# Where four gate pieces stand in a weight stream of a transformer block

**Trace summary.** The page is one execution under the profiler, slowest core; times in us unless marked ns, Lnnn a source line. Parts: engine busy times, 40 slices in busy tenths (PEclk is TensorE's granted clock), DMA queues, the critical chain, the costliest instruction groups (busy, mean ns, idle before and its releaser), DMA issues.

```text
span 239.6 us, 3261 instructions; the slowest of 8 cores (236.0 to 239.6 us)
## 1 busy us (share of the span) xinstructions
PE 212.1 (88%) x1198; PEld 172.2 (72%) x1198; DVE 185.1 (77%) x285; ACT 126.3 (53%) x212; POOL 29.9 (12%) x54
## 2 busy tenths in 40 slices
PE   7649999989988898599999989999999879699980
PEld 7438889369976888377466868887888557489980
DVE  3673676585969997937759999999999879888942
ACT  2036330134473536106659996775867378577802
POOL 5000000012028885000100000000000000000031
PEclk9999999979999999799999999999999979888885
DMA  6999999999999999999999999999999999999202
GB/s 166 311 325 319 358 331 346 328 348 344 334 357 334 345 329 304 335 336 346 316 349 336 350 332 350 339 338 346 334 351 320 310 349 328 339 342 339 86 0 88
DMA packets 11262, 74.52 MB, mean 311 GB/s; under 512 B 1255, under 2 KB 1383, under 8 KB 2670
## 3 DMA queue, kind: packets, MB, share of 16 engines
q1 hardware_dynamic: 11102, 74.05, 91.7%
q10 hardware_dynamic: 144, 0.26, 0.3%
HBM read 73.78 MB, written 0.52 MB: 310 GB/s over the span
## 4 chain that ended last, share of the span: by engine, by line
PE 38%; DVE 27%; DMA 24%; SPq 4%; ACT 4%; issue 2%; DVEq 0%; ACTq 0%
DMA RING<-in_stream 24%; DVE RINGLO L896 13%; PE PS L1324 7%; PE PS L1375 7%; PE PS L1251 6%; DVE RING L790 3%; PE PS L1114 3%; DVE SUMG L795 3%; SPq L296 3%; PE PS L1387 3%; PE PS L1105 2%; PE PS L1016 2%; DVE NEGM L844 1%; ACT PR L498 1%; SPq L304 1%
## 5 line engine op out<-in xcount | busy, mean ns | idle before, releaser
L896 DVE TENSOR_TENSOR RINGLO<-RING,RINGHI 128x1024 fp32r<-128x1024 f32 (+1 forms) x68 | 77.8, 1189 | 6.8 <-ACT RINGHI L558 6.8
L558 ACT ACTIVATE RINGHI<-RING 128x1024 fp32r<-128x1024 f32 (+1 forms) x68 | 65.9, 1028 | 20.9 <-DMA RING<-in_stream 19.4
L1324 PE MATMUL PS<-RINGLO,H2THI 128*128 128x512 f32 x80 | 32.1, 401 | 1.3 <-DVE RINGLO L896 1.3
L1324 PE MATMUL PS<-RINGHI,H2TLO 128*128 128x512 f32 x80 | 31.3, 391 | 0.0
L1324 PE MATMUL PS<-RINGHI,H2THI 128*128 128x512 f32 x80 | 31.2, 390 | 0.0
L1062 PE MATMUL PS<-WKVS,XT 128*128 128x192 f32 x128 | 23.6, 333 | 1.9 <-DMA XT<-in_x_t 1.9
L1062 PEld LDWEIGHTS PS<-WKVS,XT 128*128 128x128 f32 x128 | 20.5, 190 | 5.6 <-issue 2.9
L1375 PE MATMUL PS<-RINGLO,ATHI 128*128 128x256 f32 (+1 forms) x50 | 18.2, 364 | 3.7 <-DVE RINGLO L896 2.0
L795 DVE SCALAR_TENSOR_TENSOR SUMG<-RING,CS,SUMG 128x1024 f32<-128x1024 f32 x16 | 20.5, 1282 | 0.5
L1324 PEld LDWEIGHTS PS<-RINGLO,H2THI 128*128 128x128 f32 x80 | 15.0, 188 | 4.9 <-issue 1.7
L1375 PE MATMUL PS<-RINGHI,ATLO 128*128 128x256 f32 (+1 forms) x50 | 18.1, 362 | 0.0
(11 more groups left out here) (246 smaller groups left out, 377.8 us busy)
## 6 DMA issues: line engine op xcount, KB each, us to landing
RING<-in_stream SPq DMA_DIRECT2D x58, 1024.0 KB, 17.1
XT<-in_x_t SPq DMA_DIRECT2D x4, 1024.0 KB, 19.5
WPI<-in_w_pin SPq DMA_DIRECT2D x2, 1024.0 KB, 15.5
WO<-in_w_o SPq DMA_DIRECT2D x2, 1024.0 KB, 19.1
WQ<-in_w_q SPq DMA_DIRECT2D x1, 1024.0 KB, 34.9
WKV<-in_w_kv SPq DMA_DIRECT2D x1, 768.0 KB, 9.3
WUQ<-in_w_uq SPq DMA_DIRECT2D x1, 768.0 KB, 16.9
RING<-in_stream SPq DMA_DIRECT2D x1, 512.0 KB, 19.2
```

What stands on the lines that cost most here:

```text
L558: act.activation(RINGHI[:, n % HI_SLOTS, cols], RING[:, PIECE[FFN[n]] % SLOTS, cols], ACT.Copy).then_inc(S["w_hi"], 1)
L896: dve.tensor_tensor(RINGLO[:, slot, cols], RING[:, slot, cols], RINGHI[:, n % HI_SLOTS, cols].bitcast(F32), ALU.subtract).then_inc(S["w_lo ...
L1324: ins = pe.matmul(PS[:, GU_BANK[j % 3], :], H2T[a][:, 4 * kh + k], w[b][:, k], start=(kh == 0 and k == 0 and z == 0), stop=(kh == 1 and k ...
```

**Starting point.**

| | before |
|---|---|
| time, median of 3 runs | 243.51 us (241.27 to 253.77) |
| time of the profiled execution | 241.43 us |
| its span, slowest core (core 4) | 239.6 us |
| spans of the eight cores | 236.0 to 239.6 us |
| TensorE busy | 212.1 us (88%) |
| VectorE busy | 185.1 us (77%) |
| ScalarE busy | 126.3 us (53%) |
| stream's queue | 74.05 MB, 91.7% of the DMA engines' time |
| granted TensorE clock, core 4, mean | 0.946 |

**Task.**

```python
c_act = jax.nn.silu(c)
mod = (c_act @ w_ada[l] + b_ada[l])[:, None, :]
sh1, sc1, gt1, sh2, sc2, gt2 = jnp.split(mod, N_MOD, axis=-1)
...
x = x + gt1 * mix
h = rmsnorm(x, g_ffn[l]) * (1.0 + sc2) + sh2
ff = (jax.nn.silu(h @ w_gate[l]) * (h @ w_up[l])) @ w_down[l]
x = x + gt2 * ff
return rmsnorm(x, g_final)
```

**Patch.** The four pieces of the second gate stood behind 6, 14 and 22 gate-and-up pieces and behind the fourth down piece. Now they stand behind 4, 10, 16 and 22 gate-and-up pieces, and the 11 down pieces follow one another. VectorE's sums stand behind column groups 0, 3, 6 and 9 instead of 0, 4, 8 and 10. The high and low parts of the sums, the gate's four matmuls, the two copies and the first half's residual stand one or two pieces sooner in their engines' programs.

```diff
--- before.py
+++ after.py
@@ -69,7 +69,7 @@
 GU = [("gu", i) for i in range(2 * NCH)]
 DOWN = [("down", i) for i in range(FT // 2)]
 STREAM = MODS[SC1] + MODS[SH1] + MODS[SC2] + MODS[GT1_] + [("wo", q) for q in WO_ORDER[:2]] + MODS[SH2]
-STREAM += GU[:6] + MODS[GT2_][:1] + GU[6:14] + MODS[GT2_][1:2] + GU[14:] + MODS[GT2_][2:3] + DOWN[:4] + MODS[GT2_][3:] + DOWN[4:]
+STREAM += GU[:4] + MODS[GT2_][:1] + GU[4:10] + MODS[GT2_][1:2] + GU[10:16] + MODS[GT2_][2:3] + GU[16:22] + MODS[GT2_][3:] + DOWN
 PIECE = {p: i for i, p in enumerate(STREAM)}
 
 READER = ["dve" if k == "ada" and i // 4 in (SC2, GT1_, GT2_) else "pe" for k, i in STREAM]
@@ -637,10 +637,10 @@
         a_turned(NCH - 1)
         act.activation(STD[:, 1:2], ONES[:, 0:1], ACT.Sqrt)
         for n in range(2 * NCH + 4, len(FFN)):
-            if n == 2 * NCH + 5:
+            if n == 2 * NCH + 4:
                 gate_high(1)
-            if n >= LAST - 1:
-                gate_out(2 + n - (LAST - 1), GT2[:, half(n - (LAST - 1))])
+            if n in (LAST - 3, LAST - 2):
+                gate_out(2 + n - (LAST - 3), GT2[:, half(n - (LAST - 3))])
             w_hi(n)
         squares(1)
         deviation(1)
@@ -972,18 +972,18 @@
             if j >= 1:
                 a_lo(j - 1)
             w_lo(2 * j + 5)
-            if j in (0, 4, 8, 10):
+            if j in (0, 3, 6, 9):
                 mod_sums(2)
         a_lo(NCH - 1)
         for n in range(2 * NCH + 4, len(FFN)):
             w_lo(n)
-            if n == LAST - 2:
+            if n == LAST - 3:
                 dve.wait_ge(S["down_done"], 1)
                 dve.wait_ge(S["gate_out"], 3)
                 then(dve.tensor_tensor(GATED[:, half(0)], DOWN_OUT[0], GT2[:, half(0)], ALU.mult))
-            if n == LAST - 1:
+            if n == LAST - 2:
                 dve.tensor_tensor(XO[:, half(0)], X[:, half(0)], GATED[:, half(0)], ALU.add).then_inc(S["xo_ready"], 1)
-            if n == 2 * NCH + 5:
+            if n == 2 * NCH + 4:
                 gate_low(1)
 
 
@@ -1360,7 +1360,7 @@
             hf, f = divmod(b, FT)
             if b == 4:
                 turn_a(NCH - 1)
-            if b == 24:
+            if b == 20:
                 gate(1, 0)
                 gate(1, 1)
             n, quarter = 2 * NCH + b // 4, b % 4
```

**Predicted.** Weight stream and TensorE were taken to limit in turns, TensorE ending the run. Later landing (3.1 us) and gate sums (2.60 us), less the 2.05 us pause, moved the end 3.3 us, half at full clock: 246.0 us, range 242.5 to 249.5.

**Outcome.** Slower: a run takes 2.1% more time than it did.

The changed kernel is slower: 248.89 us (median of 5 runs, 247.96 to 255.63) against 242.99 us (median of 5, 241.27 to 253.77); the ratio is 1.0206, with a 95% interval of 1.0128 to 1.0284. In a later set of runs the ratio was 1.0172 (1.0113 to 1.0231).

A forecast was written before the change was run, and what follows sets the result against it.

The forecast's parts named there:

- What moves: In the weight stream: third and fourth gate pieces move; the last gate-and-up piece and first four down pieces land 3.1 us later.
- The late product: On VectorE: the product closing the last activation columns comes at 203.7 us instead of 197.99 us (3.1 + 2.6 us).
- The pause: On TensorE, turning the last activation columns ahead of the second down piece: about 2.5 us idle.
- the slow spell: On TensorE at the first down piece: the same spell as before, where the granted clock was 0.51.
- The start of the fifth down piece: On TensorE: starts near 212.6 us instead of 209.26 us, the 2.05 us pause ahead of it gone; end moves 3.3 us.
- Half the loss for a core at full clock: A core at full clock waited later before the change, so half of the 3.3 us was taken for it.
- The clock to the end: On TensorE: extra idle time keeps the clock at full speed to the end, so the late start is worked off.
- The strongest way to no loss: The case that extra idle time keeps the clock full to the end and the time stays at 243 us.
- The copies and the residual off the path: The copies and the residual, one piece sooner, lie off the path that sets the end; no size given.

**Why the prediction was right or wrong.**

The main cause of the loss: VectorE makes the last activation product too late, behind the low parts of two down pieces that land one place later, and behind the sums of the fourth gate piece. The product came at 203.48 us on a core whose stream ran as foreseen, 197.99 us before, and TensorE paused 3.7 to 4.4 us for it on the eight cores. With this product and the silu that it reads put ahead of the down pieces, in the changed kernel, the ratio fell on one chip from 1.0172 to 1.0052, and the median span of the cores with a mean granted clock of 0.95 or more from 241.7 to 239.1 us (before: 237.6 us), with all weights in the changed order. Moving only the sums behind the product did not help (1.0199): the pause for the product fell to 0.9 to 1.6 us, but the sums then held up ScalarE ahead of the fifth down piece, and TensorE waited 2.9 to 4.1 us there. With the fourth gate piece back behind the fourth down piece, and the three others early, the ratio was 1.0051, so most of the loss hangs on the fourth.

**Direction and range: right.** About 1% slower was forecast, 246.0 us within 242.5 to 249.5 us; measured were 248.89 us, 2.06% slower. The loss was forecast at half its size, and the range held it with 0.6 us to spare, so the hit owes something to the width of the range.

**What moves: incomplete.** The forecast named the third and fourth gate pieces, the last gate-and-up piece and the first four down pieces. By the order of the stream all four gate pieces stand earlier, and the last six gate-and-up pieces, not one, come a place later. The first down piece, from which the sum starts, was rightly put one place later.

**The late product: right.** It was put at 203.7 us, from one landing place (3.1 us) and two sums (2.60 us); it came at 203.48 us. The Trainium skill, "PSUM — Partial Sum Buffer", section "Engine vs sequencer instructions", says that the queues of ScalarE and VectorE are strictly first in, first out. The trace agrees: what the product reads was there at 199.55 us, and it began 3.9 us later, behind a low part and two sums.

**The pause: too small.** About 2.5 us was forecast, from the assumption that TensorE pauses ahead of the first down piece as before and goes through it in the slow spell. It did begin the piece where it was forecast (196.84 us against 197.0 us), but without a pause on that core, and was through it at full clock near 199.8 us, in 3.0 us; before, the slowest core had taken 4.6 us for it, from 193.72 to 198.3 us. That is the missing 1.6 us of the pause of 4.13 us. The pause ahead of the piece does not decide it: four of the eight cores paused 1.6 to 2.1 us there, and these too went through the piece in 3.0 us. The slow spell (0.50, the lower of the two levels, 1.2 GHz) came behind the long pause instead. It was counted as spent before the last turn; most of it stood behind the turn, in work that sets the end. With the pause filled by idle matmuls the clock stayed at 1.00 there on six cores; the other two were at 0.81.

**The start of the fifth down piece: 212.6 us forecast, 214.04 us on core 1, 215.88 us on core 0.** This is the term that was mis-sized. On core 1 the turn came when forecast, and the 1.4 us are about what the spell behind it costs; on core 0 the first down piece also began 1.1 us later than forecast. Two cores at full clock in their last 20 us give the account, each from one profile and from different sets of runs: the last turn moved from 198.71 us (core 1, before) to 203.60 us (core 3, changed), 4.9 us; from the turn to the last matmul TensorE took 33.3 us before, with 3.3 us of pauses in it, and 31.9 us after, with none, so 1.9 us more work time. The spell is enough for that: behind the turn of core 3, ten matmuls in a row began 0.43 us apart instead of 0.23 us, an estimate of 2 us. 4.9 + 1.9 - 3.3 = 3.5 us, and the last matmuls end at 232.0 us and 235.5 us.

**Half the loss for a core at full clock: wrong.** Such a core lost the 3.5 us above, and by the medians of cores with a mean clock of 0.95 or more, on one chip, 4.1 us (237.6 to 241.7 us), not half of 3.3 us. The slowest core of each profile, at 0.81 in the tail, lost more, not 3.3 us: it ended its matmuls at 232.94 us before (core 4) and at 240.09 us after (core 7). Its last turn moved from 198.46 to 205.72 us, 7.3 us. The first down piece's high part began there at 196.13 us instead of 191.30 us, 4.8 us later where 3.1 us was forecast; no run shows why the weights of this core landed that late. From the turn to the last matmul it took 34.5 us before, with a pause of 2.05 us in it, and 34.4 us after, with none: the slower work of the spell took the place of the pause that could have taken up a delay, and the delay of the turn went to the end whole.

**The clock to the end: no help.** The strongest way to no loss was that extra idle time keeps the clock full. In the profile of before two of eight cores were at 0.81 in the tail, in the two profiles of the changed kernel eight and four. But the kernel with the sums moved behind the product lost about as much (1.0199) and had all eight cores at 1.00 from 222 us to the end of the matmuls in its profile, so 0.81 is not what the change costs by itself, and whether the change makes it more frequent stays open.

**The copies and the residual off the path: not refuted.** In the changed kernel ScalarE waited 2.0 to 4.3 us for the gate's matmuls ahead of the first copy, but TensorE did not pause behind the last turn, so this wait held up nothing that it needed. The forecast left out the high and low parts of the sums, which moved with them. All of these moved alone, with the old stream, cost 0.43% (0.05 to 0.80%): on ScalarE the high part of the sums waits 2.37 us for the sums, ahead of the fifth down piece's high part, which began at 209.06 us instead of 207.13 us. This wait is not in the changed kernel: its sums were done at 203.24 us on core 1, and their high part began at 207.06 us with no idle time in front. The copies and the residual were not tried alone.

**What to carry to other kernels.**

When a piece moves in a stream, read for each engine what stands behind its work in the program, not only when the bytes land: the small product that TensorE needed next was ready and stood behind 2.6 us of sums that nobody needed yet. Put the operation that the busiest engine waits for ahead of bulk work of the same age. In this kernel a pause further on was a reserve, which takes up a delay ahead of it; what uses up the pause uses up the reserve with it.

**What the runs showed of the hardware.**

The granted clock of 0.81 came in several profiles to pairs of cores and not to a die: in the profile of the kernel before cores 4 and 5 had it from about 206 us on while cores 6 and 7 stayed at 1.00 until their matmuls ended, and with the fourth piece put back cores 6 and 7 had it from about 133 us to the end of their matmuls, the other six never. In the first profile of the changed kernel, though, all eight cores had it from about 216 us on. The Trainium skill, "TensorE: Matmul & The Clock Gate", section "Seeing it yourself", says that a current limit takes the whole die to 13/16 (0.81). The level agrees with all these rows; the reach agrees with the changed kernel's profile and not with the two others, and the measurement decides.

The spell at 0.50 did not begin with the pause: on core 1 of the changed kernel the window from 201 to 203 us, with no matmul in it, was still at 1.00, and the window from 205 to 207 us, with TensorE busy throughout, was at 0.50. On core 7, whose pause ended at 205.72 us, the clock was at 0.50 from 204 to 210 us. So in this kernel most of what a pause cost in clock was paid after it had ended, in work that stood on the path.
